# Rows turned by diagonal matrices between output products, and four row tiles of products side by side

**Trace summary.** How to read it: one execution, slowest core, us unless ns; L and a number is a source line. 1 busy time by engine, 2 the same in 40 slices (tenths; PEclk the granted TensorE clock), 3 DMA queues, 4 the chain that set the end, 5 groups by cost and what they waited for, 6 DMA issues and landing times.

```text
span 3101.2 us, 38252 instructions
## 1 busy us (share of the span) xinstructions
PE 2766.1 (89%) x15940; PEld 2170.7 (70%) x15940; DVE 1762.4 (57%) x2701; ACT 1145.4 (37%) x1767; POOL 77.0 (2%) x142
## 2 busy tenths in 40 slices
PE   5999989989898868769999999996958999999995
PEld 3787767767677754357787888874436888888884
DVE  3114227788788762344565555653234677676775
ACT  5223223454656541334455555642132212222222
POOL 0000010000000000000000000000000000000000
PEclk9999999999999988979999999996988999999998
DMA  6232233223000103101001001103001111111111
GB/s 233 68 116 97 87 129 104 101 89 103 29 27 28 49 21 149 75 7 40 24 34 35 35 28 41 35 28 136 0 35 47 48 41 48 55 54 49 41 34 54
DMA packets 52154, 190.34 MB, mean 61 GB/s; under 512 B 5776, under 2 KB 6160, under 8 KB 51984
## 3 DMA queue, kind: packets, MB, share of 16 engines
q1 hardware_dynamic: 44640, 161.18, 14.8%
q0 software_dynamic: 7344, 26.74, 2.1%
HBM read 156.96 MB, written 30.93 MB: 61 GB/s over the span
## 4 chain that ended last, share of the span: by engine, by line
PE 78%; DVE 11%; ACT 4%; issue 2%; DMA 2%; SPq 0%; POOL 0%; POOLq 0%; DVEq 0%; ACTq 0%
PE bank L430 75%; DVE z L1424 1%; DVE states_hi L2379 1%; PE bank L2084 1%; PE bank L1203 1%; DMA w<-w_ada 1%; DVE z L1415 1%; DVE rows L2379 1%; DMA ow<-w_out 0%; DVE w_r L2279 0%; ACT z L1604 0%; ACT z L1606 0%; DVE z L1430 0%; DVE prod L2752 0%; PE bank L1053 0%
## 5 line engine op out<-in xcount | busy, mean ns | idle before, releaser
L430 PE MATMUL bank<-X_r,wp 128*128 128x512 f32 x1408 | 435.8, 391 | 0.0
L430 PEld LDWEIGHTS bank<-X_r,wp 128*128 128x128 f32 x1408 | 265.8, 189 | 55.5
L430 PE MATMUL bank<-hT_low,wp 128*128 128x512 f32 x704 | 275.6, 392 | 6.5 <-DVE hT_low L2754 6.5
L430 PE MATMUL bank<-h_low,wh 128*128 128x512 f32 x640 | 257.3, 402 | 11.0 <-DVE w_r L2279 5.8
L430 PE MATMUL bank<-h_high_r,w_r 128*128 128x512 f32 x640 | 253.2, 396 | 0.0
L430 PE MATMUL bank<-wd,fa 128*128 128x512 f32 x1056 | 243.3, 391 | 10.6 <-issue 9.0
L430 PE MATMUL bank<-h_high_r,wh 128*128 128x512 f32 x640 | 252.7, 395 | 0.0
L1728 DVE TENSOR_TENSOR prod<-bank,rows 128x512 f32<-128x512 f32 x208 | 142.5, 685 | 179.9 <-PE bank L430 179.8
L430 PEld LDWEIGHTS bank<-wd,fa 128*128 128x128 f32 x1056 | 199.1, 189 | 53.2 <-issue 9.4
L430 PE MATMUL bank<-h_low,w 128*128 128x512 f32 x528 | 210.0, 398 | 4.5 <-DVE w_r L1252 4.5
L430 PE MATMUL bank<-h_high,w 128*128 128x512 f32 x528 | 209.2, 396 | 0.0
(11 more groups left out here) (440 smaller groups left out, 5216.3 us busy)
## 6 DMA issues: line engine op xcount, KB each, us to landing
w<-w_ada SPq DMA_DIRECT2D x60, 512.0 KB, 4.8
w<-w_up SPq DMA_DIRECT2D x44, 512.0 KB, 3.7
w<-w_hg SPq DMA_DIRECT2D x40, 512.0 KB, 3.4
w<-w_in SPq DMA_DIRECT2D x33, 512.0 KB, 3.4
ahead_kept<-ahead POOLq DMA_DIRECT2D x29, 512.0 KB, 3.5
w<-w_down SPq DMA_DIRECT2D x22, 512.0 KB, 3.2
raw<-ahead_kept SPq DMA_DIRECT2D x9, 512.0 KB, 3.8
mixT<-mix_kept SPq DMA_DIRECT2D x8, 512.0 KB, 7.5
```

Source lines behind the costliest of these rows:

```text
L430: return t.e.matmul(o, lhsT, rhs, start=start, stop=stop, skip_group_check=True)
```

**Timings so far.**

| what | value |
|---|---|
| time, median of 3 runs | 3100.72 us (3099.61 to 3100.9) |
| the profiled execution | 3102.96 us, span 3101.2 us |
| TensorE matmuls busy | 2766.1 us (89%) |
| VectorE busy | 1762.4 us (57%) |
| ScalarE busy | 1145.4 us (37%) |
| share of the last chain on TensorE | 78% |
| mean granted TensorE clock | 0.946 |
| HBM read, written | 156.96 MB, 30.93 MB |

**Computes.**

```python
# end of the first block
        y = jnp.concatenate([y_rwkv, y_sb], axis=-1) @ w_out[l]
        x = x + gate[:, None, :] * y
    return rmsnorm(x, final_g)
...
# the second block, one layer, cut to what the change touches
        hl = modulate(rmsnorm_2(lat, norm_g[l, 0]), sh1, sc1)
        hc = modulate(rmsnorm_2(cx, norm_g[l, 0]), csh1, csc1)
...
            yc, yl = hgrn2_mixer(hc, hl, hg_w_in[j], lower_bounds[j], hg_gnorm[j], hg_w_out[j],
                                 not last)
...
        lat = lat + g1 * yl
        hl = modulate(rmsnorm_2(lat, norm_g[l, 1]), sh2, sc2)
        lat = lat + g2 * conv_ffn(hl, ffn_w_up[l], ffn_conv_w[l], ffn_conv_b[l], ffn_w_down[l])
...
    return rmsnorm_2(lat, final_g)
```

**Patch.** Both output stages and what follows them are rebuilt.

- Four row tiles (first stage) or three (second) are summed side by side in eight or six banks, k outermost, and each k waits only for its own loads. The loads of the first stage are put in another order: mixer rows and upper weights in turn, the two context tiles between them, the residual rows last. In the second stage the heads are taken in the order 3, 4, 5, 6, 7, 0, 1, 2, the products no longer wait for the end of the mixer stage as a whole, and the gate row is made after the fourth k.
- The scaled copies by ScalarE are gone. VectorE makes a diagonal matrix (128x128) of the inverse norms of each row tile, and TensorE multiplies the row tile by it, so that one matmul turns and scales. The diagonals and the intermediate tiles lie in other buffers.
- In the first stage the context's 8 steps come after row tile 5 and the 8 steps of rows 0 to 511 after row tile 6; in the second stage the 8 steps of rows 0 to 511 come after row tile 5. The 8 steps of rows 512 to 1023 stay in the next stage. VectorE takes the low part of step k after the middle of step k + 1 in both.
- VectorE applies the final norm to row tile t - 1 after the residual of row tile t.

```diff
+        SIDE = 4
+        order2 = [("row", w, g) for w in range(2) for g in range(NB)] + [("out", t, g) for t in range(SIDE) for g in range(NB)]
+        for t in range(SIDE, TT):
+            order2 += [("out", t, g) for g in range(NB)]
+            order2 += [("chan", "c" if t == 5 else 0, k) for k in range(KT if t in (5, 6) else 0)]
...
+        def mix_in(k):
+
+            if k >= RING:
+                return ld_ow[k - RING], 32
+            of = (IN_G, SB_Q, SB_V, SB_G)[k]
+            return ld_back[of], is_back(of, 3)[1] + 16
+
+        def out_products(t, steps, k):
+
+            t.wait_ge(*mix_in(k))
+            if k < RING:
+                t.wait_ge(*W.landed(("out", k)))
+            w = W.ap(("out", k)) if k < RING else ow[k - RING]
+            for step in steps:
+                _, at, g = step
+                n = first2[step]
+                if k == 0:
+                    t.wait_ge(*Q.free(n))
+                i = mm(t, Q.ap(n), mixT[:, k, tile_cols(at)], w[:, bank_cols(g)], k == 0, k == KT - 1)
+                if k == KT - 1:
+                    i.then_inc(Q.fill(n), 1)
...
+        def turned_rows(t, n, tiles, k):
+
+            t.wait_ge(*Q.free(n))
+            for j, (tile, diag) in enumerate(tiles):
+                i = mm(t, Q.ap(n)[:, tile_cols(j)], tile[:, tile_cols(k)], diag, True, True)
+            i.then_inc(Q.fill(n), 1)
+
+        def diagonal(v, to, cell):
+            return v.e.tensor_scalar(to, C["ident"], cell, None, ALU.mult)
...
         def out_sync(s):
             send(s, ("out", RING - 1))
             s.wait_ge(phase_done, 4)
             for k in range(KT):
+                if k == 4:
+                    for t in range(CTX // P):
+                        s.e.dma_start(ctx_rows[t], ctx[t * P:(t + 1) * P, :]).then_inc(ld_ic[t], 16)
                 s.wait_ge(*((kept_from[2], 16 * (k - 3)) if k >= 4 else (kept_from[k % 2], 16 * (k // 2 + 1))))
-                s.e.dma_start(mixT[:, k, :], mix_dram[k]).then_inc(ld_mix, 16)
+                s.e.dma_start(mixT[:, k, :], mix_dram[k]).then_inc(mix_in(k)[0], 16)
+                if k >= RING:
+                    s.e.dma_start(ow[k - RING], w_out[k]).then_inc(ld_ow[k - RING], 16)
             for t in range(TT):
                 s.e.dma_start(X[:, t, :], x[t * P:(t + 1) * P, :]).then_inc(ld_x[t], 16)
-            for i in range(KT - RING):
-                s.e.dma_start(ow[i], w_out[RING + i]).then_inc(ld_ow[i], 16)
 
         def out_tensor(t):
             t.wait_ge(phase_done, 4)
             row_tensor(t, order2[0:4], first2, 0)
-            for step in order2[4:]:
-                _, at, g = step
-                n = first2[step]
-                t.wait_ge(*Q.free(n))
+
+            for k in range(KT):
+                out_products(t, order2[4:4 + NB * SIDE], k)
+            for step in order2[4 + NB * SIDE:]:
+                if step[0] == "chan":
+                    channel_tensor(t, step, first2[step])
+                    continue
                 for k in range(KT):
-                    t.wait_ge(ld_mix, 16 * KT)
-                    if k < RING:
-                        t.wait_ge(*W.landed(("out", k)))
-                        w = W.ap(("out", k))
-                    else:
-                        t.wait_ge(ld_ow[k - RING], 16)
-                        w = ow[k - RING]
-                    i = mm(t, Q.ap(n), mixT[:, k, tile_cols(at)], w[:, bank_cols(g)], k == 0, k == KT - 1)
-                i.then_inc(Q.fill(n), 1)
+                    out_products(t, [step], k)
...
         def out_vector(v):
             v.wait_ge(phase_done, 4)
+            v.mark(v.e.scalar_tensor_tensor(out=gain_l, in0=m2a[:, 8:16, 0], scalar=1.0, in1=col("norm_g_2", 0, KT),
+                                            op0=ALU.add, op1=ALU.mult))
+            v.mark(v.e.scalar_tensor_tensor(out=gain_c, in0=m2a[:, 8:16, 1], scalar=1.0, in1=col("norm_g_2", 0, KT),
+                                            op0=ALU.add, op1=ALU.mult))
             row_vector(v, order2[0:4], first2, 0, lambda which, k: mod1[:, 16 + k:17 + k] if which == 0 else col("final_g", k))
             for g in range(4):
                 v.wait_ge(*Q.out(first2[order2[g]]))
+            v.settle()
+            v.wait_ge(x_rs, normed["c"])
+            for t in range(CTX // P):
+                diagonal(v, ctx_diag[t], cs[:, t:t + 1]).then_inc(cx_set, 1)
+
+            def finished(t):
+                v.wait_ge(x_rs, normed["x", t])
+                v.e.scalar_tensor_tensor(out=X[:, t, :], in0=X[:, t, :], scalar=ss[:, t:t + 1], in1=gain_row,
+                                         op0=ALU.mult, op1=ALU.mult).then_inc(x_out, 1)
+
+            def scaled_diagonal(t):
+                v.wait_ge(x_rs, normed["h", t])
+                diagonal(v, row_diag[t], ss[:, TT + t:TT + t + 1]).then_inc(xs2_set, 1)
+
             for t in range(TT):
                 v.wait_ge(ld_x[t], 32)
                 residual_vector(v, X, t, [first2["out", t, g] for g in range(NB)])
-                v.wait_ge(x_rs, t + 1)
-                v.e.scalar_tensor_tensor(out=X[:, t, :], in0=X[:, t, :], scalar=ss[:, t:t + 1], in1=gain_row,
-                                         op0=ALU.mult, op1=ALU.mult).then_inc(x_out, 1)
+                if t >= 1:
+                    finished(t - 1)
+                if t >= 2:
+                    scaled_diagonal(t - 2)
+                if t in (5, 6):
+                    channel_vector(v, "c" if t == 5 else 0)
+            finished(TT - 1)
+            scaled_diagonal(TT - 2)
+            scaled_diagonal(TT - 1)
...
-            for t in range(TT):
-                a.wait_ge(x_sum, 2 * t + 2)
+            for t in range(CTX // P):
+                a.wait_ge(ld_ic[t], 32)
+                a.mark(a.e.activation(sq16, ctx_rows[t], ACT.Square, accum_out=cs[:, t:t + 1]))
                 a.settle()
-                a.mark(a.e.activation(sq16, X[:, t, :], ACT.Square, accum_out=ss[:, t:t + 1]))
+            row_rsqrt(a, cs, x_rs)
+            for which, t in norms2[1:]:
+                if which == "x":
+                    a.wait_ge(x_sum, 2 * t + 2)
+                else:
+                    a.wait_ge(x_out, t + 1)
+                cell = t if which == "x" else TT + t
                 a.settle()
-                row_rsqrt(a, ss[:, t:t + 1], x_rs)
-                a.wait_ge(x_out, t + 1)
-                a.mark(a.e.activation(sq16, X[:, t, :], ACT.Square, accum_out=ss[:, TT + t:TT + t + 1]))
+                a.mark(a.e.activation(sq16, X[:, t, :], ACT.Square, accum_out=ss[:, cell:cell + 1]))
                 a.settle()
-                row_rsqrt(a, ss[:, TT + t:TT + t + 1])
+                row_rsqrt(a, ss[:, cell:cell + 1], x_rs)
+                if (which, t) in (("h", 4), ("h", 5)):
+                    for k in range(KT):
+                        channel_scalar(a, ("chan", "c" if t == 4 else 0, k))
...
+        ctx_rows = [h2_plain[:, 6 + t, :] for t in range(CTX // P)]
+        ctx_diag = [vcx[t][:, 0:P] for t in range(CTX // P)]
+        row_diag = [otile[t % 2][:, BANK + t // 2 * P:BANK + (t // 2 + 1) * P] for t in range(TT)]
...
+            for k in range(KT):
+                yield ("chan", 1, k)
+                if k:
+                    yield ("clow", 1, k - 1)
+            yield ("clow", 1, KT - 1)
+            yield ("done", ("hidden", 1))
...
-            s.wait_ge(*out_full)
-            for t in range(CTX // P):
-                s.e.dma_start(ht[t], ctx[t * P:(t + 1) * P, :]).then_inc(ld_ic[t], 16)
...
+                return (list(zip(ctx_rows, ctx_diag)), hc_high[:, k, :], hc_low[:, k, :], gain_c[:, k:k + 1], m2a[:, k, 1:2], (cx_set, 2), k)
+            return ([(X[:, t, :], row_diag[t]) for t in range(4 * g, 4 * g + 4)], h2_high[:, k, bank_cols(g)],
+                    h2_low[:, k, bank_cols(g)], gain_l[:, k:k + 1], m2a[:, k, 0:1], (xs2_set, 4 * g + 4), (g + 1) * KT + k)
+
+        def channel_tensor(t, step, n):
+            tiles, *_, ready, _ = channel_of(step)
+            t.wait_ge(*ready)
+            turned_rows(t, n, tiles, step[2])
+
+        def channel_mid(v, step, n):
+            tiles, high, low, gain, shift, _, u = channel_of(step)
+            if u >= 2:
+                v.wait_ge(h_low, H2 + u - 1)
+            v.wait_ge(*Q.full(n))
+            v.e.tensor_scalar(otile[u % 2][:, 0:len(tiles) * P], Q.ap(n)[:, 0:len(tiles) * P], gain, shift,
+                              ALU.mult, ALU.add).then_inc(Q.empty(n), 1)
+
+        def channel_low(v, step):
+            tiles, high, low, *_, u = channel_of(step)
+            v.wait_ge(h_high, H2 + u + 1)
+            v.e.tensor_tensor(low, otile[u % 2][:, 0:len(tiles) * P], high.bitcast(F32), ALU.subtract).then_inc(h_low, 1)
+
+        def channel_vector(v, g):
+            for k in range(KT):
+                channel_mid(v, ("chan", g, k), first2["chan", g, k])
+                if k:
+                    channel_low(v, ("chan", g, k - 1))
+            channel_low(v, ("chan", g, KT - 1))
+
```

(184 more changed lines are left out.)

53 lines of the change are left out of this document (13 added, 40 removed).

**After the run.** The kernel now needs 1.7% less time.

The changed kernel took 3050.07 us (median of four runs) beside 3100.81 us before (four runs, 3099.61 to 3107.49): ratio 0.9828, 95% interval 0.9809 to 0.9848. Three of the four lay between 3046.71 and 3050.12 us; the fourth took 4078.64 us at a granted clock of 0.644, against 0.955 to 0.958 in the others, and is left out of the ratio. The profiled execution has a span of 3047.9 us, 53.3 less than the 3101.2 before.

The account below looks back on a forecast made before the run. Where the change acts, data and the row-turning chain, not TensorE, were taken as the limit. Gains of 6 + 21 + 9 + 28 = 64 us from 3100.7 gave 3037 us, range 3018 to 3064.

Parts of the forecast that it names:

- The start of the first output stage: Start of the first output stage: TensorE's 5.92 us idle for weights goes, gate and gain rows stay; about 6 us won.
- The passage into the mixer stage: From first output stage into mixer stage: 57.5 us falls to about 13 + 9 + 14 = 36, so 21 us won.
- The start of the second output stage: Between last projection and second output products: 16 us wait, about 7 given back by gate row and slow clock; 9 won.
- The passage into the feed-forward net: From second output stage into feed-forward net: 49 us falls to about 20, first up product overlapping turning steps; 28 us won.
- The stages behind should pass the gain on.: Stages after the changed places: limited by TensorE, they should pass on the whole 64 us gain.
- The rival forecast: Shared banks stall TensorE several us at each of 24 early steps, mixer stage 2% longer: about 3110 us; chance slower 0.03.

**Why the prediction was right, and where its terms were off.**

**The main cause.** The kernel became 51 us faster because TensorE waits less in two stretches, each an output product with what leads into the next stage. It had stood idle there for a serial chain of loads, norms, copies and turning steps (the matmuls that bring features onto the partitions, with VectorE's and ScalarE's work on each). From the last store of the first block's mixers to ScalarE's first gate of rows 512 to 1023 in the mixer stage 205.5 us became 178.8, from that stage's last projection to the copy of the first up products 196.7 became 165.7: 57.8 us together. TensorE was busy for 309.4 us of these stretches before and for 311.4 after; its idle time fell from 92.9 to 33.1 us. The busy time stayed nearly the same although the diagonals bring more matmul records (1016 in place of 872), while the granted clock in the two stretches rose from 0.84 and 0.88 to 0.90 and 0.97. No single part of the change carries it. Tried one at a time, with these two stretches measured:
- summing four and three row tiles side by side, so that products start with the first loads: 14.7 us (undone, with one tile at a time, the kernel took 3062.96 us in place of 3050.07);
- the scaled copies gone from the chain, for half of the rows alone: 10.2 us (with these copies back 3061.24 us), of which 6.1 lie behind the second output product and the rest is no more than equal programs differ by;
- turning steps between the products: 10.0 us (with the steps behind the products again 3060.22 us), though it is what the change is named for;
- VectorE taking the low part of one step behind the middle of the next: 11.0 us in the feed-forward passage, added alone to the kernel before (3092.49 us in place of 3100.86).

These sum to 45.9 of 57.8 us. That is a rough account: three parts were taken from the changed kernel and one was added to the kernel before, where it acts on 16 steps behind the products and not on 8, so that parts can overlap. The rest wasn't tried alone. The chain before shows a candidate for most of it, 9 us behind the last product of the first output stage, in which ScalarE took the norms of the context rows and copied these and the first four row tiles; the change norms the context rows ahead of the products:
```profile
1300.75 1.14 ACT sq L2413 x2
1301.91 1.16 ACT sq L2413 x2
...
1303.65 2.19 ACT ht L2418 x2
1305.84 4.16 ACT ht L2424 x4
1310.00 0.32 ACT hc_high_r L2438
```

**The forecast.** It was 3037 us with a range of 3018 to 3064; the direction held, the time lies in the range, and the gain, 51 us, was 13 short of the 64 forecast. That TensorE waits at these places and would wait less was right; most of the sizes were not, steps 3 to 5 each had a link wrong, and some sums came out near by luck. Its steps:

1. *The start of the first output stage, 6 us.* Right in kind, too small: the products with their wait took 120.7 us, afterwards 122.4 with 11.0 us of turning inside, so 9.3 us less, and they began 0.6 us sooner after the last mixer store. The wait of 5.92 us for the weights was priced; the matmuls on the slow clock around it were not (before, four products took 5.26 us ahead of the wait, where the rate at full clock, 0.43 us for each of their eight records, gives 3.4 us).
2. *The passage into the mixer stage, 21 us.* From last product to last turning step 57.3 us became 30.7, with 11.0 us more turning between products (13 were forecast). With a slightly faster projection behind it that is 16.9 us. The term that was too small is what stays behind the last product, put at 23 us: 9 for two norms, 14 for eight turning steps. The first of these steps began after 6.8 us, but the steps took 23.8: for 14.7 us of them the chain lies on TensorE, which does projections of the context and of rows 0 to 511 between the steps' matmuls. Steps 1 and 2 together make the 26.8 us measured, where 27 were forecast; each was off by 4 us, in opposite directions, so the agreement is luck.
3. *The start of the second output stage, 9 us.* It won 5.6. The step assumed products from soon after the end of the last projection; TensorE idled 7.6 us more, as mixer rows were queued for loading behind a weight tile whose slot that very projection held. With the mixer rows queued ahead of the weights the wait went and the second stretch became 8.6 us shorter, though the whole time, 3053.45 us, does not show it. The forecast read when data are wanted and not what the load stands behind.
4. *The passage into the feed-forward net, 28 us.* It won 25.4: from the last product to the end of the first up products 67.6 us became 34.9, with 7.3 us of turning moved inside. This step had its overlap wrong: it took off 9 us for a first up product running inside the turning steps. That overlap was there before too: in both kernels the window of the passage holds 89 matmul records, 64 of them for turning (64 tiles before, 32 after) and 24 for that first up product, and 72 follow. Without it the forecast's own terms, 9 of turning moved, 5 of norm and load and 13 of steps, leave 22 us of 49. They measured 7.3, 3.5 and 14.7, which leaves 23.5; and the 72 matmuls behind ran 1.9 us faster, at a granted clock of 1.00 in place of 0.89, which was not forecast. That the result came near 28 is luck.
5. *"The stages behind should pass the gain on."* This step failed. The feed-forward net's 1056 down matmuls took 396 ns in place of 389, and the stage became 6.6 us longer, though nothing in it had changed but the buffers' places. With the down weights moved to a multiple of 64 bytes they took 389 ns and the stage 759.1 us, against 766.1 with the change and 759.5 before. The forecast hadn't looked at addresses.

Sum: 57.8 won in the passages (64 forecast), 6.6 lost in the feed-forward net, 4.6 less in the mixer stage and 2.4 more ahead of the change, both within what executions of the same program differ by: 53.4, against 53.3 between the two spans.

*The rival forecast*, that shared banks make TensorE wait at the early turning steps and the mixer stage runs 2% longer, did not happen: in the first output stage's 122.44 us, turning steps included, matmuls were busy 122.42, in the second's 123.23 us 121.81, and the mixer stage took 780.1 us in place of 784.6, which is within what equal programs differ by.

**What to carry to other kernels.**

Where a stage of matmuls waits for a passage, list every link of the chain behind the last product, and ask of each whether it could run before that product, in another engine, or in turn with its neighbour; here four such parts were worth some 10 to 15 us each when tried alone, and the one that names the change was not the largest. For a load, look up what stands ahead of it in its queue. After any change of buffers compare the duration of matmuls that the change didn't touch.

**What the hardware showed that was not expected.**

Turning a 128x128 tile by a diagonal matrix takes TensorE twice the time of a transpose. The timeline before, transposes at the fast clock (start us, us, instruction):
```profile
2288.11 0.27 PE L2705 MATMUL bank<-fc,fval 128*128 128x128 f32 x1
2288.22 0.27 PE L2705 MATMUL bank<-fc,fsq 128*128 128x128 f32 x1
```
The timeline after, 32 tiles turned by diagonals, which appear as 64 records:
```profile
2212.12 7.31 PE L430 MATMUL bank<-states_hi,h_high 128*128 128x128 f32 x64
2219.27 1.88 PE L430 MATMUL bank<-w,hc_high 128*128 128x512 f32 x4
```
A transpose is one record and one starts every 0.11 us; a tile turned by a diagonal is two, and one starts every 0.22 us (7.15 us for 32). Over the 80 tiles turned between products (32 there and 48 in the first output stage, 18.3 us), half of the time, by this estimate, is the price of doing without the copies. On the slower clock the transposes before started 0.21 us apart, as did the 24 from 2304.97 to 2309.93 us, so there they were no faster than the turned tiles between products are.

A down matmul of 128x512, with the activations fa as the stationary operand and the down weights wd as the moving one (both rounded float32), took 389 ns (median) when both operands lay 32 bytes past a multiple of 64 or both on one, and 396 ns when only the moving one lay 32 bytes past it; over 1056 of them the stage grew by about 7 us. The Trainium skill, "SBUF — State Buffer", Operand start alignment, asks for a start at a multiple of the element size; all three layouts meet that, and they differ in speed. And stages whose program was the same differed between executions, by up to 12 us ahead of the change and by 7.0 us in the mixer stage, which hides single effects of 6 to 9 us in whole times and is why stage lengths were used.
